# Moving ten weight splits of each layer from VectorE to GpSimd in a two-layer hybrid decoder trunk

**Profiler page.** The page is one execution under the profiler, slowest core; times in us unless marked ns, Lnnn a source line. Parts: engine busy times, 40 slices in busy tenths (PEclk is TensorE's granted clock), DMA queues, the critical chain, the costliest instruction groups (busy, mean ns, idle before and its releaser), DMA issues.

```text
span 1592.2 us, 20078 instructions
## 1 busy us (share of the span) xinstructions
PE 1481.8 (93%) x8186; PEld 1236.5 (78%) x8186; DVE 687.4 (43%) x1250; ACT 512.5 (32%) x874; POOL 566.6 (36%) x392
## 2 busy tenths in 40 slices
PE   5999996989899999999989999879898999999999
PEld 4888975657888888888868888756588888888887
DVE  6636466563433311333175454666534243113321
ACT  4443216342333212322234423253423323122320
POOL 3061023463244444434412500244622344434433
PEclk9999998999999999999989989989999999999999
DMA  6225120100423323332222321201002332333321
GB/s 166 82 58 123 27 54 1 28 1 1 86 81 104 99 89 98 98 106 91 82 81 82 87 67 27 54 1 27 1 21 60 106 88 91 99 106 95 90 100 73
DMA packets 182859, 112.67 MB, mean 71 GB/s; under 512 B 46576, under 2 KB 170480, under 8 KB 182768
## 3 DMA queue, kind: packets, MB, share of 16 engines
q1 hardware_dynamic: 182768, 111.39, 24.7%
HBM read 108.49 MB, written 2.88 MB: 70 GB/s over the span
## 4 chain that ended last, share of the span: by engine, by line
PE 81%; DVE 10%; ACT 4%; POOL 3%; issue 2%; DMA 0%; SPq 0%; ACTq 0%; POOLq 0%; DVEq 0%
PE ps L494 64%; PE ps L767 3%; PE ps L605 3%; PE ps L754 1%; DVE arena L256 1%; PE ps L774 1%; PE ps L533 1%; PE ps L737 1%; PE ps L738 1%; DVE arena L1433 1%; PE ps L455 1%; DVE st L244 1%; ACT w_hi L916 1%; POOL arena L1244 1%; ACT hT_lo L925 1%
## 5 line engine op out<-in xcount | busy, mean ns | idle before, releaser
L1160 POOL TENSOR_TENSOR w_lo<-w_raw,w_hi 128x2048 fp32r<-128x2048 f32 (+1 forms) x78 | 351.2, 4503 | 541.3 <-ACT w_hi L916 541.3
L916 ACT ACTIVATE w_hi<-w_raw 128x2048 fp32r<-128x2048 f32 (+1 forms) x100 | 188.8, 1888 | 608.4 <-PE ps L494 608.0
L494 PE MATMUL ps<-hT_hi,w_lo 128*128 128x512 f32 x928 | 231.4, 392 | 0.0
L494 PE MATMUL ps<-hT_hi,w_hi 128*128 128x512 f32 x896 | 225.0, 393 | 0.0
L494 PE MATMUL ps<-hT_lo,w_hi 128*128 128x512 f32 x896 | 222.7, 391 | 0.0
L494 PEld LDWEIGHTS ps<-hT_hi,w_lo 128*128 128x128 f32 x928 | 174.7, 189 | 36.1
L494 PEld LDWEIGHTS ps<-hT_lo,w_hi 128*128 128x128 f32 x896 | 168.1, 188 | 35.2 <-issue 0.3
L494 PEld LDWEIGHTS ps<-hT_hi,w_hi 128*128 128x128 f32 x896 | 168.0, 189 | 34.7 <-issue 0.3
L1720 DVE TENSOR_TENSOR ffn_tmp<-ps,ffn_tmp 128x512 f32<-128x512 f32 x44 | 30.4, 691 | 296.3 <-ACT ffn_tmp L1138 296.3
L1671 DVE TENSOR_TENSOR aT_lo<-ffn_tmp,aT_hi 128x512 fp32r<-128x512 f32 x44 | 143.7, 3267 | 30.8 <-ACT aT_hi L925 30.8
L494 PE MATMUL ps<-w_hi,aT_hi 128*128 128x512 f32 (+1 forms) x608 | 131.2, 343 | 0.0
(11 more groups left out here) (273 smaller groups left out, 1943.6 us busy)
## 6 DMA issues: line engine op xcount, KB each, us to landing
w_raw<-in_w_gate_up SPq DMA_DIRECT2D x88, 512.0 KB, 5.0
w_raw<-in_w_in SPq DMA_DIRECT2D x20, 1024.0 KB, 5.4
w_raw<-in_w_down SPq DMA_DIRECT2D x16, 1024.0 KB, 5.0
w_raw<-in_w_out SPq DMA_DIRECT2D x32, 256.0 KB, 4.2
w_raw<-in_w_down SPq DMA_DIRECT2D x8, 768.0 KB, 4.4
w_raw<-in_w_in SPq DMA_DIRECT2D x2, 1120.0 KB, 5.5
w_raw<-in_w_in SPq DMA_DIRECT2D x2, 1056.0 KB, 5.8
x_tok<-in_x SPq DMA_DIRECT2D x4, 512.0 KB, 5.3
```

The lines of the kernel that those rows point to most:

```text
L494: mm = nc.tensor.matmul(out_ap, a(ab, k), b(bb, k), start=first and i == 0, stop=last and i == len(kts) - 1)
L916: nc.scalar.activation(whi[:, c % 2, 0:kt * w], raw[:, c % 2, 0:kt * w], ACT.Copy).then_inc(S["w_hi"], 1)
L1160: nc.gpsimd.tensor_tensor(wlo[:, c % 2, 0:kt * w], raw[:, c % 2, 0:kt * w], whi[:, c % 2, 0:kt * w].bitcast(F32), ALU.subtract).then_inc(S ...
```

**Old kernel.**

- time, median of 3: 1594.1 us (1592.87 to 1597.59)
- profiled execution, its own time: 1594.1 us
- its span: 1592.2 us
- TensorE (PE) busy: 1481.8 us, 93%
- VectorE (DVE) busy: 687.4 us, 43%
- GpSimd (POOL) busy: 566.6 us, 36%
- ScalarE (ACT) busy: 512.5 us, 32%
- chain that ended last: PE 81%, DVE 10%, ACT 4%, POOL 3%

**Task.**

```python
for l in range(DEPTH):                       # DEPTH = 2, SEQ = 512, D_MODEL = 1024, float32
    h = rms_norm(x, attn_norm[l])
    proj = h @ w_in[l]                       # columns of three mixers
    (gq, gk, gv, gz, gb, ga, nq, kcmp, vcmp, kslc, vslc, kwin, vwin, ngate,
     cb, cc, cx) = jnp.split(proj, split_at, axis=-1)
    o_gdn = ...   # short conv + silu, chunked gated delta rule (triangular solve), rms norm, gate
    o_nsa = nsa_attention(...)   # compressed, selected and window branches, gated
    o_conv = cb * causal_depthwise_conv(cc * cx, conv_w[l])
    x = x + jnp.concatenate([o_gdn, o_nsa, o_conv], axis=-1) @ w_out[l]
    h2 = rms_norm(x, ffn_norm[l])
    gate, up = jnp.split(h2 @ w_gate_up[l], 2, axis=-1)
    x = x + (jax.nn.silu(gate) * up) @ w_down[l]
```

**Change tried.** The ten subtractions that make `w_lo` of chunks 2 to 11 leave VectorE's program and go into GpSimd's, at fixed places among its other work. The second semaphore and the helper that chose between the two are dropped; all waits on these chunks go to the one semaphore `w_lo`.

```diff
@@ PER_LAYER
-    ... "w_lo": 40, "w_lo_dve": 10,
+    ... "w_lo": 50,
@@ waits of the DMA queue and of TensorE
-        def lo_done(c, layer):
-
-            if 2 <= c < N_IN:
-                return S.at("w_lo_dve", c - 1, layer)
-            return S.at("w_lo", c + 1 if c < 2 else c - N_IN + 3, layer)
-
-                sp.wait_ge(*lo_done(c - 2, l))
+                sp.wait_ge(*S.at("w_lo", c - 1, l))
...
-                        pe.wait_ge(*lo_done(c, l))
+                        pe.wait_ge(*S.at("w_lo", c + 1, l))
...
@@ -1202,6 +1196,9 @@
             chain(nc.gpsimd.memset(Ti, 0.0))
             nc.gpsimd.affine_select(out=Ti, in_=Ti, compare_op=ALU.not_equal, fill=1.0, base=0,
                                     pattern=[[-1, 16], [1, 16]], channel_multiplier=0).then_inc(S["tiinit"], 1)
+            split_lo(2)
+            split_lo(3)
+            split_lo(4)
             pool.wait_ge(*S.at("g", 1, l))
             make_trig(0)
             make_trig(1)
@@ -1209,20 +1206,27 @@
             pool.wait_ge(*S.at("gtm", 6, l))
             pool.wait_ge(*S.at("qkn", 1, l))
             scaled(qd, gtm[:, :, 0:GW], 3).then_inc(S["qdec"], 1)
+            split_lo(5)
             scaled(kbe, gtm[:, :, GW:2 * GW], 4)
             scaled(kdec, gtm[:, :, GW:2 * GW], 5)
             scaled(vb, gtm[:, :, 2 * GW:3 * GW], 1).then_inc(S["vbs"], 1)
             make_trig(2)
             make_trig(3)
+            split_lo(6)
             pool.wait_ge(*S.at("gr", NT, l))
             nc.gpsimd.memset(at(11264, 4096), 0.0).then_inc(S["tdzero"], 1)
+            split_lo(7)
             pool.wait_ge(*S.at("d_in", 128, l))
             ob = offblk[:].rearrange("p (o c) -> p o c", o=1).broadcast_to([P, NT * GH, P])
             nc.gpsimd.tensor_tensor(L, L, ob, ALU.mult).then_inc(S["Lmask"], 1)
+            split_lo(8)
             nc.gpsimd.affine_select(out=qkT, in_=qkT, compare_op=ALU.is_ge, fill=0.0, base=0,
                                     pattern=[[0, NT * GH], [1, P]], channel_multiplier=-1).then_inc(S["qkmask"], 1)
+            split_lo(9)
             one_minus(0)
+            split_lo(10)
             one_minus(1)
+            split_lo(11)
             one_minus(2)
             pool.wait_ge(*S.at("qseed", 1, l))
             newton(st[:, 4, :], st[:, 2, :], st[:, 6, :])
@@ -1320,12 +1324,6 @@
                 dve.wait_ge(*S.at("cy", j + 1, l))
                 dve.nop().then_inc(S["ev_dve"], 1)
 
-            def split_lo(c):
-                dve.wait_ge(*S.at("w_hi", c + 1, l))
-                kt, w = chunk_shape(c)
-                V.tensor_tensor(wlo[:, c % 2, 0:kt * w], raw[:, c % 2, 0:kt * w], whi[:, c % 2, 0:kt * w].bitcast(F32),
-                                ALU.subtract).then_inc(S["w_lo_dve"], 1)
-
             def cmp_hidden():
                 dve.wait_ge(*S.at("cmp", 1, l))
                 for k in range(2):
@@ -1502,10 +1500,7 @@
             dve.wait_ge(*S.at("conv_w", 96, l))
             slots = 0
             for n in range(len(GROUPS)):
-                c, g = GROUPS[n][0], GROUPS[n][1]
-                name = CHUNKS[c][0]
-                if 1 <= c < N_IN - 1 and g == 0 and c != 6:
-                    split_lo(c + 1)
+                name, g = CHUNKS[GROUPS[n][0]][0], GROUPS[n][1]
                 if n >= HOP_GROUP:
                     for _ in range(2):
                         if slots < 7 * NT:
@@ -1528,7 +1523,6 @@
                 if 13 <= n <= 16:
                     decays(n - 13)
                 if n == 17:
-                    split_lo(7)
                     diag_solve()
                 if n == 23:
                     dve.wait_ge(*S.at("ngth", 1, l))
```

More of the change, by code:

```diff
@@ L67 @@
     "silu": 22, "ssq1": 4, "ssq_next": 4, "state": 4, "szero": 1, "tdzero": 1, "tiinit": 1, "trig": 4, "up_mul": 22,
-    "vbs": 1, "vnew": 4, "w1": 32, "wS": 4, "w_hi": 50, "w_in0": 656, "w_in1": 656, "w_lo": 40, "w_lo_dve": 10,
-    "x_down": 16, "x_res": 16, "zth": 1,
+    "vbs": 1, "vnew": 4, "w1": 32, "wS": 4, "w_hi": 50, "w_in0": 656, "w_in1": 656, "w_lo": 50, "x_down": 16,
+    "x_res": 16, "zth": 1,
 }
@@ L439, in sync_layer @@
                 for c in range(2):
-                    sp.wait_ge(*lo_done(N_CHUNKS - 2 + c, l))
+                    sp.wait_ge(*S.at("w_lo", N_CHUNKS - 1 + c, l))
                     _, c0, w, _ = CHUNKS[c]
@@ L486, in first_group @@
                     nc.tensor.matmul(out_ap, a(0, k), b(1, k), start=False, stop=False)
-                pe.wait_ge(*lo_done(lo_ready - 1, l))
+                pe.wait_ge(*S.at("w_lo", lo_ready, l))
                 three_pass(out_ap, a, b, 2, range(KD), False, True, S["mm"])
```

**Estimate beforehand.** TensorE was taken to bound the kernel, busy for 93% of the span. Per layer 2.2 + 2.6 = 4.8 us, for two layers 9.6 us: 1594.1 + 9.6 = 1603.7, say 1603.5 us, range 1597 to 1610 us.

**After the run.** New time over old: 1.0076, so slower.

The changed kernel took 1607.06 us (median of 4 runs, 1605.93 to 1608.52), beside 1595.59 us for the kernel before in the same measurement. The ratio is 1.0076, with a 95% interval from 1.0059 to 1.0091: slower by 12.1 us (0.0076 x 1595.59), between 9.4 and 14.5 us. The profiled execution took 1606.22 us, its span is 1604.5 us.

The account below looks back on a forecast made before the run.

Parts of the forecast that it names:

- a wait of TensorE for an operand that GpSimd now makes later: At the hop needing `one_minus(2)`, now behind chunk 11's split: TensorE stands still for 2.6 us per layer.
- VectorE held while GpSimd splits: Compressed-key norm: chunk 9's split delays L1349 some 4.5 us; less the 2.27 us split gone, about 2.2 us net per layer.
- The slower engine: Projection splits: 4.7 us on GpSimd in place of 2.3 us on VectorE has slack and starves no chunk.
- The diagonal solve: Slowed by similar waits for split 7 and 8, but its result expected to land before the first hop.
- The strongest way to a faster time: VectorE not held in norm, takes away more hop waits than `one_minus(2)` adds: 2.5 us a layer gained, 1589 us; faster 0.08.

**Why the prediction was right, and which term was too small.**

The time of the change was forecast as 1603.5 us (1597 to 1610) beside 1594.1, a loss of 9.6 us; measured were 1607.06 us beside 1595.59, a loss of 12.1 us (9.4 to 14.5). The forecast had two costs: a wait of TensorE for an operand that GpSimd now makes later, and VectorE held while GpSimd splits. Both are there, and both were sized too low, the first one more.

**The main cause is the order of GpSimd's program.** The split of the projection's last chunk, chunk 11, was put ahead of the third `one_minus`, a GpSimd operation of 1.3 us that writes an operand of the next hop. (A hop is one step of the delta-rule inverse, which TensorE takes between the passes of the projection.) In the kernel before, this `one_minus` ran at 195.86 us, while chunk 11's `w_hi` was done only near 200.7. GpSimd takes its program in order, so `one_minus` now had to wait for that `w_hi` and for the split of 4.58 us, and TensorE waited 2.45 us for it in each layer. With only these two swapped, the split still on GpSimd, the kernel took 1599.01 us, ratio 1.0023 instead of 1.0076: 0.53%, or 8.5 us, came from the order alone.

**This term was sized too low.** The forecast had 2.6 us a layer, TensorE's bare wait; the wait was 2.45. What it left out is the clock behind the wait. The eight matmuls after the hop took 3.36 us in the first layer and 3.46 in the second instead of 2.09, and the mean granted clock of the 5 us from the hop on was 0.66 instead of 1.00, partly at 1.2 GHz. From the second hop to the transposes that close the hops, the first layer took 85.08 us instead of 80.81. That is 4.27 us, and with as much in the second layer 8.5 us, as measured. With the two swapped this stretch took 80.80 us, and the eight matmuls 2.09. A hint stood in the first layer of the kernel before, where the same kind of matmuls behind another wait of TensorE took 3.60 us; behind the same wait in its second layer they took 2.09:

```profile
226.67 1.16 PE L605 MATMUL ps<-arena 128*128 128x128 f32 x8 [3.46 <-DVE arena L1490]
227.58 3.60 PE L494 MATMUL ps<-hT_hi,w_lo 128*128 128x512 f32 x8
...
1017.90 1.16 PE L605 MATMUL ps<-arena 128*128 128x128 f32 x8 [3.46 <-DVE arena L1490]
1018.82 2.09 PE L494 MATMUL ps<-hT_hi,w_lo 128*128 128x512 f32 x8
```

**The hold of VectorE came as forecast; its price was 2.7 us a layer in place of 2.2.** While GpSimd made chunk 9's split, VectorE's product of 31 x 128 in the norm of the compressed keys took 4.68 us instead of 0.28, from 0.08 us after the split began to 0.1 us after it ended. It was forecast to start late; it started on time and stood still, which comes to the same. TensorE waited 3.26 us for the keys. Part of it came back, since VectorE no longer had a split of 2.27 us behind the norm and the second hop's wait for it fell from 1.56 to 0.18 us. Up to the second hop TensorE lost 2.73 us in the first layer of the two traces. The clock fell behind the wait for the keys as well (the first eight matmuls took 2.08 us in place of 1.21), but the second hop had to wait for VectorE even so.

What holds VectorE is the GpSimd instruction, for as long as it runs: with that split cut to 64 columns, and the rest of that `w_lo` left as it was, the split took 0.33 us, the product 0.39, and the kernel 1599.06 us, ratio 1.0016. With chunk 9's split alone back on VectorE the product took 0.28 us and the kernel 1604.75 us, ratio 1.0055 against 1.0076; these intervals overlap. The price shows with chunk 11's split behind `one_minus`: there the kernel took 1599.01 us (ratio 1.0007 to 1.0039) with chunk 9's split on GpSimd and 1594.47 us (0.9968 to 1.0002) with it on VectorE, a difference of 4.5 us.

The Trainium skill, "SBUF — State Buffer", section "Who interferes with whom", says that a VectorE instruction with two SBUF inputs contends with a GpSimd instruction that reads SBUF, that their shared port is an exclusive lock, and that the order of issue decides which of the two is blocked. The trace agrees: 4.68 us beside a split of 4.63 that came first, 0.39 beside one of 0.33. Products with one input in PSUM kept their 0.69 us while a split ran.

**The slower engine cost nothing measurable by itself.** A split of 4.6 us on GpSimd in place of 2.3 us on VectorE starved no chunk: no wait of TensorE was for a split. With chunk 9's split on VectorE and chunk 11's behind `one_minus`, eight splits a layer stayed on GpSimd and the kernel took 1594.47 us, ratio 0.9985 (0.9968 to 1.0002). The diagonal solve, a VectorE stage that GpSimd's splits also hold, still ended 5.5 us later there and no hop waited for it, as forecast.

**The strongest way to a faster time did not come about.** It needed VectorE free in the norm, and fewer waits of the hops for VectorE. The second hop's wait did shrink by 1.4 us (1.56 to 0.18), but only because TensorE arrived later: VectorE's copy that it waited for came 2.7 us later too.

**What to carry to other kernels.**

When work moves to an engine that executes in order, look at what stands behind it in that program and at when its input comes: here one split on the wrong side of one small instruction cost 8.5 us in the two layers, while eight splits a layer on an engine that takes twice as long cost nothing measurable. Then look at which short VectorE instructions with two SBUF operands run while a long GpSimd one does, and whether someone waits for them. Price a new wait of TensorE with the matmuls behind it, which may run at the lower clock, and not only with its length.

**What the runs showed of the hardware that was not expected.**

- Behind a wait of TensorE of 2.45 us the granted clock fell mostly, not always. The eight matmuls behind it took 3.36 and 3.46 us in the two layers of the changed kernel. With only chunk 9's split put back they took 3.61 us in the first layer and 2.09 in the second, as without the wait; the mean clock of 1004.2 to 1009.2 us was 1.00 there:

```profile
1004.25 1.13 PE L604 MATMUL ps<-arena 128*128 128x128 f32 x8 [2.44 <-POOL arena L1187]
1005.13 2.09 PE L493 MATMUL ps<-hT_hi,w_lo 128*128 128x512 f32 x8
```

- The clock also fell with no wait ahead of it. In the execution profiled with chunk 11's split moved, its mean was 0.68 and 0.67 in two stretches of the compressed-key stage in which TensorE is busy throughout; before it was 0.83 and 1.00 in the same stretches:

```profile
129.00:139.00 10.00, 10.00 (x107) 10.00 (x105) 7.16 (x17) 0.00 (x0) 2.07 (x2) 0.68 0.09 29
139.00:150.00 11.00, 11.00 (x51) 8.92 (x52) 2.63 (x11) 1.35 (x2) 0.00 (x0) 0.67 0.45 72
```

```profile
129.00:139.00 10.00, 10.00 (x105) 9.57 (x104) 6.15 (x12) 0.60 (x2) 0.00 (x0) 0.83 0.12 32
139.00:150.00 11.00, 11.00 (x87) 9.66 (x87) 4.69 (x20) 2.70 (x3) 0.00 (x0) 1.00 0.56 118
```

- Two VectorE operations on one tensor of 128 x 32 with constants were held too. They took 0.18 us each before. In the changed kernel the first ended with chunk 11's split (202.84 to 207.42 us on GpSimd) and the second with the `one_minus` behind it (to 208.64):

```profile
205.84 1.61 DVE L1458 TENSOR_SCALAR st<-st 128x32 f32<-128x32 f32 x1
207.48 1.19 DVE L1459 TENSOR_SCALAR st<-st 128x32 int32<-128x32 int32 x1
```
